# Score products of a chunked RWKV-7 stage: 64-row matmuls on alternating array halves in place of block-diagonal factors

## The chip, the cores and the metric

One Trainium2 chip, all 8 of its cores (two dies of four). Each core runs the same program on data of its own. The metric is device time in microseconds (us) of the slowest core, for one execution of the whole program; lower is better.

## What is computed

An inference step of a two-layer encoder: layer A is RWKV-7 time mixing, layer B a sliding-window attention, each followed by an output projection, a layer norm and a gated embedding. The change is in layer A alone. Its reference is a scan over time, per head of 64 values:

```python
def step(S, inp):
    r_t, w_t, k_t, v_t, kk_t, a_t = inp
    sa = jnp.einsum('bhvk,bhk->bhv', S, -kk_t)
    S = (S * w_t[:, :, None, :] + sa[..., None] * (kk_t * a_t)[:, :, None, :]
         + v_t[..., None] * k_t[:, :, None, :])
    return S, jnp.einsum('bhvk,bhk->bhv', S, r_t)
```

The kernel does this in chunks of 128 time steps. For each of 16 heads it needs 128x128 matrices of inner products over the head's 64 values: factor A with factor B (this triangular matrix is then inverted), A with K, and, where outputs are wanted, R with B and R with K. These are the score products.

## The kernel before

The program runs in stages, one after the other: a1 makes the factors of 17 tiles (16 tiles of 128 prompt rows and a tile with the core's 16 sample rows) and writes them to HBM; a2 makes values and gates; a3 is the chunk stage; then come an output stage, the attention stage b, and a second output stage. Nothing of one stage overlaps the next.

Stage a3 (`phase_a3`) is a loop of 18 steps on five engines that are written out apart and meet in semaphores. In step t, TensorE inverts the matrix of tile t in six levels (`level`, lines L1335, L1345, L1347; the sample tile has three), and fills four slots in each level with other work, from the table that `plan(t)` makes: slot 0 and 1 after the first products of the two groups of 8 heads, slot 2 and 3 after their second products. Into the slots go

- the chain of tile t-1: `sa` (L1421) and `p` (L1439, L1440) for all tiles; `rs` (L1397, L1398) and `o` (L1428, L1382) as well for the last four tiles, 13 to 16, which `full` names because this core's outputs are read there;
- the eight score units of tile t+1, one for each block j of two heads (`scores`, L1305, L1307), and their transposes (`turn`, L1316);
- for tiles 0 to 12 the value projection (`values`, L1453 to L1455), 16 units of three matmuls.

After the levels come the residual products (`correct`, L1362, L1363) with the `x` part of the chain (L1410, L1382) and the correction (L1375).

The factors lie with 128 partitions as two heads of 64 rows each. A score product may not mix the two heads, so one side is loaded as a block-diagonal tensor (`bd_a`, `bd_b`, and `bd_r` for `rs`): 128 partitions x 8 blocks x 256 columns, whose off-diagonal quarters are zero. One unit is then two f32 matmuls with 128 rows and 256 columns. The profiler counts each f32 matmul as two MATMUL records with a weight load each; they are called passes here, so that a unit has four passes. Even and odd j use the two PSUM banks `psc0` and `psc1` (`pch0` and `pch1` for `rs`), and VectorE reads each bank out with one masked multiply (`take_scores` L1657, `take_rs` L1687). GpSimd and ScalarE then make the negative, the f16 copy and its low part (L1601, L1514, L1609).

On VectorE the order in a step is fixed: after each level's two mask products (L1696) come, after level 0, the mix of the value rows (L1680), after level 1 the state update (L1733, L1739) that waits for the last `p`, and after each of levels 0 to 3 two `take_scores`. SyncE holds one queue for all loads; a wait in it holds up every load behind it.

## Time and profile before

| | us |
|---|---|
| median of 3 runs | 2151.2 |
| lowest, highest run | 2149.52, 2253.1 |
| span of the slowest core in the profiled execution | 2144.7 |
| spans of the 8 cores | 2119.6 to 2144.7 |
| TensorE busy | 1850.3 |
| VectorE busy | 1243.2 |
| ScalarE busy | 906.4 |
| GpSimd busy | 601.1 |

The profile gives no time of its own for the profiled execution besides its span; the span lies 6.5 us below the median of the runs, which is what stands around the first and the last instruction. One run of the three, at 2253.1 us, was disturbed, and the median hardly depends on it. Busy time of TensorE counts a matmul from its start to the end of its pipeline, so that it overstates how full the array is; the distance from one start to the next says more.

### The profile page before, as it was taken

The numbers are of one execution on the slowest core, as the hardware profiler recorded it, in microseconds if no ns is written. First come the engines' busy times: TensorE is split into PE (matmuls) and PEld (weight loads), VectorE is DVE, ScalarE is ACT, GpSimd is POOL, SyncE is SP. The second block draws the span as 40 slices with busy tenths as digits, with TensorE's granted clock in tenths as the row PEclk, the third lists the DMA queues.
The fourth block names the chain that finished last, engine by engine and source line by source line (L and its number), as shares of the span: only waits on it lengthen the run. The fifth ranks groups of instructions, "written<-read, shape, count | busy, mean of one in ns | idle before, by whom it ended". The sixth has DMA issues, their size and how long they took to land. (4 is left out here: it accounts for less than half of the span.)

```text
span 2144.7 us, 34427 instructions; the slowest of 8 cores (2119.6 to 2144.7 us)
## 1 busy us (share of the span) xinstructions
PE 1850.3 (86%) x13668; PEld 1348.2 (63%) x13668; DVE 1243.2 (58%) x1985; ACT 906.4 (42%) x1513; POOL 601.1 (28%) x425
## 2 busy tenths in 40 slices
PE   6888898899679499999999999888888599589788
PEld 4555565555345377778777777787777355377544
DVE  6988788877585555565556655645514442245342
ACT  5776676655352244443344444422202232344231
POOL 4444444433244332233223232213201032100010
PEclk8988888899889799999999999998865799698789
DMA  5423222255561622333333322425223620532141
GB/s 168 153 104 114 99 107 104 105 198 173 178 234 70 138 70 71 93 76 71 80 80 74 86 70 61 103 72 138 86 87 108 224 76 20 169 107 69 36 156 34
DMA packets 171675, 228.50 MB, mean 107 GB/s; under 512 B 55942, under 2 KB 96678, under 8 KB 171516
## 3 DMA queue, kind: packets, MB, share of 16 engines
q1 hardware_dynamic: 171516, 226.29, 35.4%
q8 instruction: 110, 1.80, 0.4%
q14 instruction: 49, 0.40, 0.1%
HBM read 164.38 MB, written 61.88 MB: 105 GB/s over the span
## 5 line engine op out<-in xcount | busy, mean ns | idle before, releaser
L1522 ACT CAST a_tu<-a_pm 128x512 f16<-128x512 f32 x198 | 116.8, 590 | 339.7 <-PE a_pu L1347 339.7
L1657 DVE TENSOR_TENSOR a_sc<-a_psc,masks 128x512 f32<-128x512 f32 x136 | 92.3, 689 | 184.7 <-PE a_psc L1307 178.2
L1601 POOL TENSOR_TENSOR a_sc<-a_sc,masks 128x512 f32<-128x512 f32 x68 | 99.4, 1462 | 334.4 <-DVE a_sc L1657 334.4
L756 PE MATMUL a_pk<-a_wk,a_mix_high 128*128 128x512 f32 x272 | 156.5, 575 | 0.0
L1696 DVE TENSOR_TENSOR a_mp<-a_pm,masks 128x512 f16<-128x512 f32 x198 | 129.9, 683 | 45.8 <-PE a_pm L1335 45.6
L1345 PE MATMUL a_pm<-a_tu,a_mp 128*128 128x64 f16 x1584 | 121.6, 194 | 19.5 <-DVE a_mp L1696 18.4
L1345 PEld LDWEIGHTS a_pm<-a_tu,a_mp 128*128 128x128 f16 x1584 | 108.4, 99 | 32.7 <-DVE a_mp L1696 31.4
L1347 PE MATMUL a_pu<-a_mp,a_tu 128*128 128x64 f16 x1584 | 121.1, 194 | 0.0
L1522 ACT CAST a_tu<-a_pu 128x512 f16<-128x512 f32 x198 | 118.5, 598 | 0.0
L1864 POOL TENSOR_TENSOR out_z<-out_z,out_par 128x1024 f32<-128x1024 f32 x7 | 16.6, 2369 | 353.2 <-DVE out_z L1859 353.2
L1453 PE MATMUL a_pch<-wv,a_mix_high 128*128 128x512 f32 x208 | 107.7, 518 | 7.6 <-issue 7.0
L1347 PEld LDWEIGHTS a_pu<-a_mp,a_tu 128*128 128x128 f16 x1584 | 102.4, 98 | 14.8 <-issue 0.6
L1305 PE MATMUL a_psc<-a_bd_b,a_fac_a 128*128 128x256 f32 x272 | 91.2, 418 | 22.9 <-DMA a_bd_a<-factors 21.2
L757 PE MATMUL a_pk<-a_wk,a_mix_low 128*128 128x512 f32 x272 | 108.5, 399 | 0.0
L758 PE MATMUL a_pk<-a_wk_low,a_mix_rough 128*128 128x512 bf16 x272 | 107.2, 394 | 0.0
L517 ACT COPY a_stage<-a_pout 128x512 f32<-128x512 f32 x110 | 63.3, 582 | 69.2 <-PE a_pout L432 68.6
L1710 DVE TENSOR_TENSOR a_ufin<-a_psc,a_tu 128x512 f32<-128x512 f32 x68 | 47.0, 692 | 75.2 <-PE a_psc L1375 75.2
L591 POOL TENSOR_TENSOR a_tw<-a_tw,a_one 128x512 f32<-128x512 f32 x34 | 38.5, 1133 | 170.2 <-ACT a_tw L493 170.2
L1335 PEld LDWEIGHTS a_pm<-a_tu,a_na 128*128 128x128 f16 x1584 | 71.1, 99 | 23.8 <-ACT a_tu L1522 6.8
L1382 PE MATMUL a_pch<-a_tok,a_sc 128*128 128x64 f32 (+1 forms) x544 | 85.2, 284 | 0.0
L1609 POOL TENSOR_TENSOR a_n_low<-a_sc,a_na 128x512 f16<-128x512 f32 x68 | 79.8, 1204 | 16.4 <-PE a_pm L1363 16.4
L1454 PE MATMUL a_pch<-wv,a_mix_low 128*128 128x512 f32 x208 | 82.6, 397 | 0.0
(352 smaller groups left out, 5388.4 us busy)
## 6 DMA issues: line engine op xcount, KB each, us to landing
factors<-a_stage SPq DMA_DIRECT2D x110, 256.0 KB, 2.3
a_wr<-in_a_w_in SPq DMA_DIRECT2D x8, 2048.0 KB, 8.9
a_xs<-in_x_tiles SPq DMA_DIRECT2D x21, 516.0 KB, 4.1
tok_b<-a_bh SPq DMA_DIRECT2D x34, 256.0 KB, 2.1
tok_k<-a_kh SPq DMA_DIRECT2D x34, 256.0 KB, 2.1
a_fac_a<-factors SPq DMA_DIRECT2D x17, 512.0 KB, 4.2
a_bd_b<-factors SPq DMA_DIRECT2D x34, 256.0 KB, 4.5
a_fac_k<-factors SPq DMA_DIRECT2D x17, 512.0 KB, 6.6
```

Source lines behind the costliest of these rows:

```text
L756: nc.tensor.matmul(out, high[:, j, :], w_high[:, j, cols], start=(j == 0), stop=False)
L757: nc.tensor.matmul(out, low[:, j, :], w_high[:, j, cols], start=False, stop=False)
L758: last = nc.tensor.matmul(out, rough[:, j, :], w_low[:, j, cols], start=False, stop=(j == n - 1))
L1305: nc.tensor.matmul(out[:, 0:2 * P], fac_a[t % 2][:, j, :], bd_b[:, j, :, :].rearrange("p e t -> p (e t)"), start=True, stop=True)
L1345: nc.tensor.matmul(pm[g][:, cols].rearrange("p (n c) -> p n c", c=b), mp[l][:, h, :], half_cols(tu_t[:, h, 0, :], b, 0), start=True, stop= ...
L1347: last = nc.tensor.matmul(pu[g][:, cols].rearrange("p (n c) -> p n c", c=b), tu_t[:, h, 0, :], half_cols(mp[l][:, h, :], b, 1), start=True ...
L1382: last = nc.tensor.matmul(pch[j // 4][:, cols], lhsT(h), rhs[0:keys(c), h * HD:(h + 1) * HD], start=False, stop=(i == len(n) - 1))
L1453: nc.tensor.matmul(out, mix_high[:, j, :], wv[:, j, cols], start=(j == 0), stop=False)
L1522: last = nc.scalar.copy(half_cols(tu[t % 2][:, group[g], i, :], b, i), src)
L1601: nc.gpsimd.tensor_tensor(a, a, m["ident"].unsqueeze(1).to_broadcast([P, 4, P]), ALU.subtract).then_inc(nega_ready, 1)
L1657: nc.vector.tensor_tensor(sc[:, 0:2 + t % 2:1 + t % 2, 2 * j:2 * j + 2, :], psc[j % 2][:, :].rearrange("p (i e c) -> p i e c", i=2, e=2), ...
L1696: nc.vector.tensor_tensor(half_cols(mp[l][:, group[g], :], b, 1), pm[g][:, :].rearrange("p (h n c) -> p h n c", h=HH, c=b), mask, ALU.mult ...
```

## The change

`scores` and the `rs` part of `chain` now go through a new function `apart`. It takes blocks j and j+1 together, four heads: for each block, for each of two products and for each half of the rows e, one matmul with 64 rows, 128 weight columns and 128 streamed columns. Even heads (rows 0 to 63) go to bank 0, odd heads (rows 64 to 127) to bank 1. A unit is thus eight matmuls, 16 passes; there are four units for a tile in place of eight. A unit waits until VectorE has read both banks of the unit before it (`j` in place of `j - 1` in the wait). VectorE still makes one multiply for each bank.

The block-diagonal tensors and the memsets that zero them are gone. B and R are loaded as they are (`fac_s`, `fac_r`); A is loaded once instead of twice, into three buffers in turn; its load is issued ahead of those of the other scores' factors and waits for an earlier product (`x_filled`, t in place of t+1). The room for the weights of the output stage is taken from other buffers. The slots of the score units move: 3, 7, 11, 15 in place of 2, 4, .., 16, and 2, 6, 10, 14 in steps with a full chain, where `rs` stands in slots 0, 2, 4, 6 in place of 0 to 7.

```diff
             def load_scored(t):
-                load_apart(bd_b, t, B_, bd_loaded)
-                sp.dma_start(fac_k[:, :, :], io["factors"][rows(t), K_, :, :]).then_inc(bd_loaded, 16)
-                load_apart(bd_a, t, A_, bd_loaded)
+                for dst, g in ((fac_s, B_), (fac_k, K_)):
+                    sp.dma_start(dst[:, :, :], io["factors"][rows(t), g, :, :]).then_inc(scored_loaded, 16)
...
                 wait(sp, o_filled, nth(t) - 1)
-                load_apart(bd_r, t, R_, full_loaded)
...
                     if t + 2 < TILES:
+                        wait(sp, x_filled, t)
+                        load_a(t + 2)
                         sp.wait_ge(sc_filled, (t + 2) * NB)
                         load_scored(t + 2)
                     if full(t):
                         load_full(t)
-                    if t + 2 < TILES:
-                        sp.wait_ge(x_filled, t + 1)
-                        load_a(t + 2)
...
-                wait(pe, sc_taken, t * NB + j - 1)
-                out = psc[j % 2]
-                nc.tensor.matmul(out[:, 0:2 * P], fac_a[t % 2][:, j, :], bd_b[:, j, :, :].rearrange("p e t -> p (e t)"),
-                                 start=True, stop=True)
-                nc.tensor.matmul(out[:, 2 * P:4 * P], fac_k[:, j, :], bd_a[:, j, :, :].rearrange("p e t -> p (e t)"),
-                                 start=True, stop=True).then_inc(sc_filled, 1)
+                wait(pe, sc_taken, t * NB + j)
+                apart(psc, fac_s, fac_a[t % 3], fac_k, fac_a[t % 3], j, sc_filled)
+
+            def apart(banks, first, with_first, second, with_second, j, filled):
+
+                for k in range(2):
+                    for i, (lhsT, rhs) in enumerate(((with_first, first), (second, with_second))):
+                        for e in range(2):
+                            half = slice(e * HD, (e + 1) * HD)
+                            made = nc.tensor.matmul(banks[e][:, (2 * k + i) * P:(2 * k + i + 1) * P], lhsT[half, j + k, :], rhs[half, j + k, :],
+                                                    start=True, stop=True)
+                            if k == i == 1:
+                                made.then_inc(filled, 1)
...
-                    wait(pe, rs_taken, (nth(c) - 1) * NB + j - 1)
-                    apart = bd_r[:, j, :, :].rearrange("p e t -> p (e t)")
-                    nc.tensor.matmul(pch[j % 2][:, 0:2 * P], fac_b[:, j, :], apart, start=True, stop=True)
-                    nc.tensor.matmul(pch[j % 2][:, 2 * P:4 * P], fac_kr[:, j, :], apart, start=True, stop=True).then_inc(rs_filled, 1)
+                    wait(pe, rs_taken, (nth(c) - 1) * NB + j)
+                    apart(pch, fac_r, fac_b, fac_kr, fac_r, j, rs_filled)
...
-        SCORE_SLOTS, FULL_SCORES, TURN_SLOTS = (2, 4, 6, 8, 10, 12, 14, 16), (2, 3, 6, 7, 10, 11, 14, 15), (18, 24)
+        SCORE_SLOTS, FULL_SCORES, TURN_SLOTS = (3, 7, 11, 15), (2, 6, 10, 14), (18, 24)
```

TensorE around the start of level 2 in step 1, before: `a_pm` with `a_na` are the level's first products, `a_psc` a score unit, `a_pch` with `wv` a value unit.

```order
L1347 MATMUL a_pu<-a_mp_7434,a_tu_7432 128x64
L1335 MATMUL a_pm<-a_tu_7432,a_na_7430 128x64 x8
L1305 MATMUL a_psc<-a_bd_b,a_fac_a 128x256
L1307 MATMUL a_psc<-a_bd_a,a_fac_k 128x256
L1335 MATMUL a_pm<-a_tu_7432,a_na_7430 128x64 x8
L1453 MATMUL a_pch<-wv,a_mix_high 128x512
L1454 MATMUL a_pch<-wv,a_mix_low 128x512
```

The same place now (lines behind the diff stand one higher or lower):

```order
L1348 MATMUL a_pu<-a_mp_7433,a_tu_7431 128x64
L1306 MATMUL a_psc<-a_fac_s,a_fac_a 128x128 x2
L1306 MATMUL a_psc<-a_fac_a,a_fac_k 128x128 x2
L1306 MATMUL a_psc<-a_fac_s,a_fac_a 128x128 x2
L1306 MATMUL a_psc<-a_fac_a,a_fac_k 128x128 x2
L1336 MATMUL a_pm<-a_tu_7431,a_na_7429 128x64 x16
L1452 MATMUL a_pch<-wv,a_mix_high 128x512
```

The score work that stood between the first products of the two groups now stands ahead of both, at the end of level 1, and the two groups' first products follow each other at once.

SyncE's queue in one turn of its loop at the start of the stage, before, with the semaphores waited for:

```order
L1209 DMA a_bd_b<-factors 64x8x128 [waits a3_sc_filled]
L1209 DMA a_bd_b<-factors 64x8x128
L1214 DMA a_fac_k<-factors 128x1024
L1209 DMA a_bd_a<-factors 64x8x128 x2
L1204 DMA a_fac_a<-factors 128x1024 [waits a3_x_filled]
```

And now:

```order
L1206 DMA a_fac_a<-factors 128x1024
L1211 DMA a_fac_s<-factors 128x1024 [waits a3_sc_filled]
L1211 DMA a_fac_k<-factors 128x1024
```

The load of A moved ahead of the wait for the scores, and five loads behind that wait became two.

## Rows read from the trace of the kernel before

**Rows 1.** Head of the page, and the granted TensorE clock in 40 slices.
```profile
span 2144.7 us, 34427 instructions; the slowest of 8 cores (2119.6 to 2144.7 us)
...
PEclk8988888899889799999999999998865799698789
```

**Rows 2.** Stretches of stage a3: length, each engine's busy us (instructions), PEclk, DMA, GB/s.
```profile
1014.70:1062.90 48.20, 46.11 (x546) 37.62 (x545) 28.54 (x51) 19.77 (x36) 14.48 (x11) 1.00 0.32 78
1352.60:1394.80 42.20, 35.10 (x498) 31.79 (x498) 26.06 (x43) 16.72 (x32) 12.62 (x11) 1.00 0.42 96
1461.00:1532.50 71.50, 62.56 (x609) 57.90 (x610) 34.86 (x55) 20.44 (x37) 20.01 (x12) 0.83 0.39 104
1598.70:1660.00 61.30, 56.76 (x229) 48.22 (x228) 22.31 (x29) 13.11 (x17) 6.60 (x3) 0.56 0.34 111
```

**Rows 3.** Groups of instructions: busy us, mean ns, idle before and what ended it.
```profile
L1657 DVE TENSOR_TENSOR a_sc<-a_psc,masks 128x512 f32<-128x512 f32 x136 | 92.3, 689 | 184.7 <-PE a_psc L1307 178.2
...
L1305 PE MATMUL a_psc<-a_bd_b,a_fac_a 128*128 128x256 f32 x272 | 91.2, 418 | 22.9 <-DMA a_bd_a<-factors 21.2
```

**Rows 4.** Timeline of TensorE in the attention stage: start us, length us.
```profile
1918.89 1.16 PE L2384 MATMUL b_ps<-b_kT,b_x 64*128 64x128 f32 x8
1919.98 0.66 PE L2340 MATMUL b_pturn<-masks,b_s 128*128 128x128 f32 x4
```

**Rows 5.** The same stretch, weight loads of TensorE (PEld).
```profile
1918.89 0.96 PEld L2384 LDWEIGHTS b_ps<-b_kT,b_x 64*128 64x128 f32 x8 [0.23 <-issue]
...
1920.36 0.97 PEld L2396 LDWEIGHTS b_po<-b_v,b_pT 128*128 128x128 f32 x8
```

**Rows 6.** Timeline of TensorE in the step from 1014.7 us, levels 0 to 2.
```profile
1025.07 0.68 PE L1305 MATMUL a_psc<-a_bd_b,a_fac_a 128*128 128x256 f32 x2
...
1026.49 0.46 PE L1439 MATMUL a_pch<-a_sa,a_tok 128*128 128x128 f32 x2
...
1027.46 0.40 PE L1335 MATMUL a_pm<-a_tu,a_na 128*128 128x64 f16 x8
...
1028.67 0.60 PE L1305 MATMUL a_psc<-a_bd_b,a_fac_a 128*128 128x256 f32 x2
...
1029.54 0.40 PE L1335 MATMUL a_pm<-a_tu,a_na 128*128 128x64 f16 x8
...
1036.20 0.47 PE L1453 MATMUL a_pch<-wv,a_mix_high 128*128 128x512 f32 x1 [0.58 <-issue]
```

**Rows 7.** Timeline of VectorE in the same step.
```profile
1032.74 1.78 DVE L1733 TENSOR_TENSOR a_st<-a_pch,a_st 64x256 f32<-64x256 f32 x4 [1.12 <-PE a_pch L1440]
1034.56 1.39 DVE L1739 TENSOR_TENSOR a_st<-a_st,a_f 64x512 f32<-64x512 f32 x2
1035.98 1.29 DVE L1657 TENSOR_TENSOR a_sc<-a_psc,masks 128x512 f32<-128x512 f32 x2
1037.18 1.28 DVE L1696 TENSOR_TENSOR a_mp<-a_pm,masks 128x512 f16<-128x512 f32 x2
```

**Rows 8.** Timeline of ScalarE in the same step.
```profile
1024.79 1.08 ACT L1527 ACTIVATE a_sa<-a_pch 128x512 f32<-128x512 f32 x2 [4.14 <-PE a_pch L1421]
```

**Rows 9.** Loads issued by SyncE ahead of the first full chain.
```profile
1384.34 1.25 SPq L1209 DMA_DIRECT2D a_bd_b<-factors  x2
...
1397.35 0.43 SPq L1239 DMA_DIRECT2D a_fac_r<-factors  x1
```

**Rows 10.** TensorE at the first `rs` unit, and at the first score unit of the stage.
```profile
1405.73 1.22 PE L1397 MATMUL a_pch<-a_bd_r,a_fac_b 128*128 128x256 f32 x2 [5.61 <-DMA a_fac_r<-factors]
...
716.52 1.19 PE L1305 MATMUL a_psc<-a_bd_b,a_fac_a 128*128 128x256 f32 x2 [21.16 <-DMA a_bd_a<-factors]
```

**Rows 11.** Loads at the start of the stage.
```profile
704.31 0.61 SPq L1214 DMA_DIRECT2D a_fac_k<-factors  x1
704.96 1.29 SPq L1209 DMA_DIRECT2D a_bd_a<-factors  x2
```

**Rows 12.** A stretch of a full step at a low clock, columns as in rows 2.
```profile
1495.00:1513.00 18.00, 17.32 (x122) 16.77 (x122) 2.78 (x5) 3.79 (x8) 1.65 (x1) 0.62 0.00 1
```

More of the change, by code:

```diff
@@ L1054, in phase_a3 @@
         FULL = TILES - PRE
-        fac_k, fac_a = sb("fac_k", [P, NB, P]), [sb(f"fac_a{i}", [P, NB, P]) for i in range(2)]
+        fac_k, fac_s = sb("fac_k", [P, NB, P]), sb("fac_s", [P, NB, P])
+        fac_a = [sb(f"fac_a{i}", [P, NB, P]) for i in range(3)]
         placed = []
-        for n, shape in (("fac_b", [P, NB, P]), ("fac_r", [P, NB, P]), ("bd_r", [P, NB, 2, P]),
+        for n, shape in (("fac_b", [P, NB, P]), ("fac_r", [P, NB, P]),
                          ("sc_r", [P, 2, NH, P]),
@@ L1063, in phase_a3 @@
             place += 4 * int(np.prod(shape[1:]))
-        fac_b, fac_r, bd_r, sc_r, gates, o, tmp = placed
-        bd_a, bd_b = (sb(f"bd_{n}", [P, NB, 2, P]) for n in "ab")
+        fac_b, fac_r, sc_r, gates, o, tmp = placed
+        spare = sb("spare", [P, 2, D])
         dec = [sb(f"dec{i}", [P, 2, NB]) for i in range(2)]
@@ L1124, in phase_a3 @@
         FULL_RS, FULL_SA, FULL_O, FULL_P = (0, 8), (8, 10), (12, 16), (17, 20)
-        SCORE_SLOTS, FULL_SCORES, TURN_SLOTS = (2, 4, 6, 8, 10, 12, 14, 16), (2, 3, 6, 7, 10, 11, 14, 15), (18, 24)
-        rooms = [a[:, :, :, :].rearrange("p j e t -> p (j e t)")[:, i * D:(i + 1) * D] for a in (bd_a, bd_b) for i in range(2)]
-        rooms += [a[:, :, :].rearrange("p j t -> p (j t)") for a in (fac_k, fac_a[1 - T % 2], sc[:, 0, 0:HH, :], sc[:, 0, HH:NH, :])]
+        SCORE_SLOTS, FULL_SCORES, TURN_SLOTS = (3, 7, 11, 15), (2, 6, 10, 14), (18, 24)
+        rooms = [spare[:, i, :] for i in range(2)]
+        rooms += [a[:, :, :].rearrange("p j t -> p (j t)")
+                  for a in (fac_k, fac_s, *(fac_a[i] for i in range(3) if i != T % 3), sc[:, 0, 0:HH, :], sc[:, 0, HH:NH, :])]
         w_src = io["a_w_out"][0].rearrange("(j p) n -> p j n", p=P)
@@ L1230, in load_full @@
                     sp.wait_ge(v_filled, 2 * PRE)
-                    sp.wait_ge(r_zeroed, 2)
+                    sp.wait_ge(r_zeroed, 1)
                     for e in range(2):
@@ L1409, in chain @@
                             pe.wait_ge(s0_loaded, 32)
-                    nc.tensor.matmul(out, fac_a[c % 2][:, j, :], state(c)[:, j, :], start=True, stop=False)
+                    nc.tensor.matmul(out, fac_a[c % 3][:, j, :], state(c)[:, j, :], start=True, stop=False)
                     last = add_heads(c, j, [(lambda h: sc[0:k, 1 + c % 2, h, :], tok[:, 2, :])])
@@ L1471, in plan @@
                 if t > 0 and full(t - 1):
-                    for part, at in (("rs", FULL_RS), ("sa", FULL_SA), ("o", FULL_O), ("p", FULL_P)):
+                    spread(links("rs")[::2], *FULL_RS)
+                    for part, at in (("sa", FULL_SA), ("o", FULL_O), ("p", FULL_P)):
                         spread(links(part), *at)
@@ L1477, in plan @@
                 if t < T:
-                    for j in range(NB):
-                        slots[FULL_SCORES[j] if t > 0 and full(t - 1) else SCORE_SLOTS[j]].append((scores, t + 1, j))
+                    for j in range(0, NB, 2):
+                        slots[(FULL_SCORES if t > 0 and full(t - 1) else SCORE_SLOTS)[j // 2]].append((scores, t + 1, j))
                     spread([(turn, t + 1, q) for q in range(4)], *TURN_SLOTS)
@@ L1499, in step @@
                     correct(t, lambda q: run([(chain, t, "x", j) for j in (2 * q, 2 * q + 1)]))
-            pe.wait_ge(zeroed, 5)
-            for j in range(NB):
+            pe.wait_ge(zeroed, 1)
+            for j in range(0, NB, 2):
                 scores(0, j)
@@ L1793, in step @@
                     finish_y(dve, nc.vector, FULL)
-            for dst in (bd_b, bd_a):
-                for e in range(2):
-                    nc.vector.memset(dst[e * HD:(e + 1) * HD, :, 1 - e, :], 0.0).then_inc(zeroed, 1)
             nc.vector.memset(st_prompt[:, :, :], 0.0).then_inc(zeroed, 1)
```

25 lines of the change are left out of this document (11 added, 14 removed).

## The prediction

> **What bounds the kernel now.** I read the head and the clock slices first [rows 1], then stretches of the chunk stage [rows 2], then one step of it engine by engine [rows 6 to 8]. The stage runs from about 700 to 1660 us of the 2144.7 us span, and nothing outside it is touched. In a typical step of 48.2 us TensorE is busy 46.1 us at a granted clock of 1.00; VectorE has 28.5, ScalarE 19.8 [rows 2]. There are 13 such steps (0 to 12), so TensorE's own work sets the pace there. It isn't alone: the step from 1352.6, which has no value units, still takes 42.2 us with TensorE busy 35.1, so that the chain through VectorE shows as soon as filler is missing. In the full steps (14 to 16, some 66 to 72 us) the clock falls to 0.83, and in the last one to 0.56 [rows 2].
>
> **The price of one unit.** Before, a unit (four passes of 256 columns) holds TensorE for 29.54 - 28.67 = 0.87 us, and a little more where its first weights come late (first two passes 0.68 instead of 0.60 us) [rows 6]. I take 0.9. Its group has 272 records, two for each of 136 units [rows 3].
>
> After, a unit has 16 passes of 64 rows and 128 columns, eight for each half, and replaces two old ones: it must stay under 1.8 us to save anything. The nearest row is the attention stage's: eight such passes, all on one half, hold TensorE from 1918.89 to 1919.98, 1.09 us, with the change of row mode on either side in it [rows 4]. If the two halves work side by side, the new unit costs the same, 1.1 us. If they don't, it costs at most twice that, 2.2, less one entry and exit: 2.0. No row shows passes on alternating halves, so the price is bounded by 1.1 and 2.0, a gain of 0.7 or a loss of 0.2 us for each pair. Neither end is nearer by a row. I take 1.1, because the halves read other rows and the even and odd products go to different banks, so that nothing the trace shows is common to them but the weight loads; that is the first rival.
>
> On this the trace is open: two passes in a row use the same half (an f32 matmul is two), so the other half's weights must be fetched past a waiting matmul. The Trainium skill ("TensorE: Matmul & The Clock Gate", the part on issuing a matmul) says that weight loads are pulled ahead of matmuls when the row groups don't conflict; by that rule a unit costs 1.1 us. No row here shows it.
>
> **A typical step.** On TensorE alone 8 x 0.9 - 4 x 1.1 = 2.8 us leave. Not all of it counts, as I see by walking through the levels.
>
> Level 0: with no score unit in slot 2, TensorE comes to the first `p` before ScalarE has copied `sa` (24.79 + 1.08 = 1025.87) [rows 8]; that unit starts at 1025.9 instead of 1026.49 [rows 6]. `p` (0.97 from 26.49 to 27.46), score unit 1.1, first products 0.24, `p` 0.97, first products, `p`: the second products of level 1 start near 1030.4, against about 1031.1 before, where they waited for VectorE's two masks behind a late score reading. 0.6 to 0.7 is gained.
>
> Levels 1 and 2: VectorE's state update waits for the last `p` and takes 32.74 to 35.98; behind it stand two score readings (1.29) and the first mask product (0.68), which TensorE's next second products need: 32.74 to 37.9 [rows 7]. The change leaves this chain as it is and only lets it start 0.6 us earlier. The score units taken from slots 6 and 8 were cover for it, and for ScalarE's copy that the value units wait for (0.58 idle before 1036.20 [rows 6]). So of the first four old units' gain, 4 x 0.9 - 2 x 1.1 = 1.4, only 0.6 is paid out; the other 0.8 becomes waiting.
>
> Levels 2 and 3: value units (some 0.8 us each) fill the slots. The new unit in slot 11 must be read in two pieces (1.3), a first-block product and the mask product follow (another 1.3), and meanwhile TensorE has three value units and two lots of first products, 2.8 us: just enough. Here 1.4 is paid in full. Levels 4 and 5 keep no score unit.
>
> Sum 2.0 us a step, 26 for the 13. The bounds are 0.6 and 2.8 at a unit of 1.1.
>
> **Step 13** has no value units, so a score unit lies in VectorE's chain itself: one reading more behind the unit, one unit of 0.9 fewer ahead. About 1.3 us less.
>
> **The loads.** At the first full chain the score loads start at 1384.34, `fac_r` is issued at 1397.35 [rows 9], and TensorE waits 5.61 us, to 1405.73, for it [rows 10]. Between stand 0.5 MB each of B, K, A and of R twice, B and K again, and the sample state. A (now issued before the wait for the scores) and the second R are gone: 2.75 of 3.75 MB are left, and the pieces are rows of 4 KB in place of 512 B. In proportion 21.4 us become 15.7, to 1400.0; the wait all but ends. I take 5.5 us. The triple buffer makes the early load of A free: what it waits for is a step old. The second such wait in the last step is for `tok_v`, which nothing shortens.
>
> At the start of the stage TensorE waits to 716.52 for `bd_a` [rows 10], which was issued 704.96 behind `fac_k` at 704.31 [rows 11]. Now three loads of 0.5 MB are the last, issued by about 704: 4.5 us less. But the first four units have nothing beside them: each waits for both banks to be read (two readings of 0.69 us [rows 3] and the way there and back), 1.1 + 1.6 at full clock, 3.7 at half. The eight old ones, two banks in turn, took about 10 us; the new ones some 12.5. Net 2 less.
>
> **Full steps 14 to 16.** `rs` has eight units too, so TensorE loses 16 x 0.9 - 8 x 1.1 = 5.6 us a step. But VectorE has in each of levels 0 and 1 two mask products, four `rs` and two score readings, 8 x 0.65 = 5.2 us, more than TensorE then has beside them (4.6), and every second `rs` unit waits until the one before it is read. The rest of such a step hangs on the normalisation and the copies. I take 2 us a step, 6 in all; the ends are -2 and 5.6. In the last step only `rs` is left, at a clock of 0.56 [rows 2], bare as at the start: 4 x 3.7 = 14.8 against 11.3 us before at half clock, nothing at full. I take a loss of 2.
>
> **Sum.** 26 + 1.3 + 5.5 + 2 + 6 - 2 = 38.8. Against the profiled span 2144.7 + 6.5 around it, which is the median 2151.2: **2112 us**, 1.8% less.
>
> **Rivals.**
> 1. *The halves take turns.* What speaks for it: in the attention stage, eight weight loads for 128 streamed columns last 0.96 us and eight for 64 columns 0.97 [rows 5]. The pace is thus that of the loads, not of the streaming, and the change doubles the loads. If only one load runs at a time, a unit is 2.0 us. A typical step then loses 0.7 (0.1 in level 1, the rest where the two late units are longer than VectorE's cover): +9; step 13 +1.4; full steps +3 each (8 x 0.2 and more waits for the readings), +9; the last +7; start +1; loads -5.5. Together +22: 2173. The Trainium skill ("TensorE: Matmul & The Clock Gate", LDWEIGHTS) says that a load's time goes by columns, whatever the rows: by that rule alone half-height loads are no cheaper, and the unit is 2.0 unless they overlap.
> 2. *Overlap in part*, a unit of about 1.5: halfway, 2140.
> 3. *The clock.* In the full steps a stretch ran at a mean of 0.62 over 18 us [rows 12], some 13.5 us at half speed, after waits of about 1 us for VectorE and ScalarE. If the new waits in level 2 (0.8 us beyond the 0.58) bring that into every typical step, each loses half of 13.5, 6.7 us: 13 x 6.7 = 87, on 2112 makes 2199, slower than before by over 2%. It decides from the point where TensorE's gaps lower the clock; the step from 1352.6 speaks against it, with 7 us idle and a clock of 1.00 [rows 2].
> 4. *VectorE's chain costs less than I think*, since the level's waits partly lay there already: 2.8 in typical steps and 4 in the full ones: -55, 2096. That is the likeliest case's own low end.
>
> **How the numbers follow.** The likeliest case, side by side, gets 0.57 (2095 to 2127); in part 0.13 (2127 to 2155); in turns 0.25 (2155 to 2190); the clock 0.05. From 2095 to 2178 holds 8 in 10: it leaves out 0.04 below, a part of the second case's upper end and the clock. Over 2% from 2151, about what a measurement of this kernel tells from no change, means below 2108 or above 2194. Of the side-by-side case I put 0.2 below 2108, where fewer of the waits appear; above 2194 stand the clock case and a bad end of taking turns, 0.05. Within: 0.75.
>
> **What would show it.** A unit from its first pass to the next instruction: 1.1 or 2.0 us. Typical steps 46.2 us apart instead of 48.2, and 48.9 if the halves take turns. An idle time of about 0.5 us before the first `p` and of 1 us or so before the second products of level 2 for VectorE. The wait for `fac_r` gone, stage a3's first pass 4 to 5 us sooner after its loads begin. Wrong would be a unit much over 1.3 us, clock slices of less than 1.00 in typical steps, or full steps that grow.

## The result and the profile after

| | before | after |
|---|---|---|
| median, us | 2151.51 (4 runs) | 2131.76 (4 runs) |
| lowest, highest run, us | 2149.52, 2253.1 | 2127.54, 2137.76 |
| span of the slowest core, profiled execution, us | 2144.7 | 2133.5 |
| spans of the 8 cores, us | 2119.6 to 2144.7 | 2104.7 to 2133.5 |
| mean granted clock of the cores | 0.895 to 0.907 | 0.877 to 0.890 |

The ratio is 0.9914, with a 95% interval of 0.9888 to 0.994. The kernel became 19.7 us faster, where 39 were forecast. In some runs the cores of one die kept a lower clock and the time was longer; ratios, and the medians of the experiments below, leave these runs out, and in the profile of `halves_late`, where cores 4 to 7 were so disturbed, the stage took as long on them as on the others (995.9 and 995.4 us).

The head of the page after, with TensorE, the clock slices and the DMA line (to be read against [rows 1]):

```profile
span 2133.5 us, 35585 instructions; the slowest of 8 cores (2104.7 to 2133.5 us)
...
PE 1817.2 (85%) x14217; PEld 1335.9 (63%) x14340; DVE 1234.7 (58%) x1981; ACT 905.6 (42%) x1513; POOL 599.8 (28%) x424
...
PEclk9888888899969699999999999877855799698789
...
DMA packets 133999, 217.56 MB, mean 102 GB/s; under 512 B 54998, under 2 KB 56822, under 8 KB 133836
```

The packets fell from 171675, 228.50 MB. TensorE is busy 33 us less than the 1850.3 us of before, and yet only half of the forecast arrived. The clock slices show where to look: the flat stretch of the typical steps still reads 9, but at its end stands 8778557 where [rows 1] have 9988657, and that stretch is the late steps and what follows.

**The unit.** One score unit of a typical step, TensorE (start, length, line, tiles, rows*columns, shape; xN passes in the row):

```profile
1035.52 0.49 PE L1306 MATMUL a_psc<-a_fac_s,a_fac_a 64*128 64x128 f32 x4
1035.85 0.39 PE L1306 MATMUL a_psc<-a_fac_a,a_fac_k 64*128 64x128 f32 x4
1036.07 0.39 PE L1306 MATMUL a_psc<-a_fac_s,a_fac_a 64*128 64x128 f32 x4
1036.29 0.39 PE L1306 MATMUL a_psc<-a_fac_a,a_fac_k 64*128 64x128 f32 x4
1036.61 0.50 PE L1452 MATMUL a_pch<-wv,a_mix_high 128*128 128x512 f32 x1
```

From 1035.52 to the next instruction at 1036.61 are 1.09 us for 16 passes, to the hundredth the price of eight one-half passes in [rows 4]. Four passes start every 0.22 us, two on each half. The halves work side by side.

**A typical step.** The idle times of TensorE in one typical step on which the change bears (in brackets: idle before the row, and what ended it):

```profile
1022.26 0.49 PE L1438 MATMUL a_pch<-a_sa,a_tok 128*128 128x128 f32 x2 [0.22 <-ACT a_sa L1527]
...
1031.12 0.47 PE L1452 MATMUL a_pch<-wv,a_mix_high 128*128 128x512 f32 x1 [0.49 <-issue]
...
1033.70 0.20 PE L1346 MATMUL a_pm<-a_tu,a_mp 128*128 128x64 f16 x1 [0.95 <-DVE a_mp L1697]
```

These are the waits that were forecast, at the forecast places: ScalarE's `sa` ahead of the first `p` (0.22 us; forecast about 0.5), the copy ahead of the value units (0.58 before), and VectorE's masks ahead of the second products of level 2 (0.95 us; forecast "1 us or so"). Two more, 0.71 us ahead of the first `sa` and 0.27 ahead of the residual products, are the same before and after. Added up over the step, TensorE is idle for 2.85 us instead of 2.09, so 0.76 us of the 2.8 that leave TensorE became waiting; the forecast had 0.8. 500 us of typical steps on core 0, before and after (columns as in [rows 2]):

```profile
800.00:1300.00 500.00, 478.91 (x5632) 389.00 (x5628) 295.91 (x527) 205.19 (x375) 148.79 (x102) 1.00 0.31 78
```

```profile
800.00:1300.00 500.00, 470.21 (x6205) 391.41 (x6247) 305.72 (x552) 214.12 (x391) 158.14 (x109) 1.00 0.23 67
```

The clock is 1.00 in both; VectorE, ScalarE and GpSimd get more done in the same 500 us, because the steps follow each other at 46.2 us instead of 48.3.

**The loads.** The start of the stage after (SPq: DMA issued by SyncE), and the first chain with `rs`, TensorE:

```profile
715.42 1.90 ACT L1588 CAST a_mp<-masks 128x2048 f16<-128x2048 f32 x1 [7.28 <-PEq L183]
...
716.52 0.42 SPq L1211 DMA_DIRECT2D a_fac_k<-factors  x1
...
722.60 0.80 PE L1306 MATMUL a_psc<-a_fac_s,a_fac_a 64*128 64x128 f32 x4 [15.10 <-DMA a_fac_k<-factors]
...
726.10 0.80 PE L1306 MATMUL a_psc<-a_fac_s,a_fac_a 64*128 64x128 f32 x4 [1.42 <-DVE a_sc L1657]
...
1386.06 0.49 PE L1306 MATMUL a_pch<-a_fac_r,a_fac_b 64*128 64x128 f32 x4 [0.81 <-ACT a_xs L1527]
...
1389.54 0.49 PE L1306 MATMUL a_pch<-a_fac_r,a_fac_b 64*128 64x128 f32 x4 [1.50 <-DVE a_sc_r L1688]
...
1395.84 0.49 PE L1306 MATMUL a_pch<-a_fac_r,a_fac_b 64*128 64x128 f32 x4 [1.31 <-DVE a_sc_r L1688]
...
1406.86 0.49 PE L1427 MATMUL a_pch<-a_st,a_fac_r 128*128 128x128 f32 x2 [1.92 <-ACT a_sa L1527]
```

The wait of 5.61 us for `fac_r` [rows 10] is gone. It was the longest of the eight cores' waits; their mean was 4.2 us. In its place stand 0.81 us for ScalarE, then 1.50 and 1.31 us ahead of every second `rs` unit, which now waits until both banks are read. The bare units at the stage's start come 3.50 us apart (722.60, 726.10), forecast 3.7.

**The late steps.** Steps 13 to 17 after, one row each and then the whole (core 6, the slowest; columns as in [rows 2]):

```profile
1339.90:1385.10 45.20, 37.16 (x534) 34.98 (x530) 25.82 (x44) 16.64 (x33) 10.33 (x8) 0.85 0.44 135
1385.10:1458.50 73.40, 61.82 (x675) 59.35 (x672) 33.91 (x54) 18.16 (x35) 13.38 (x9) 0.75 0.20 66
1458.50:1524.30 65.80, 53.95 (x679) 51.40 (x677) 35.63 (x56) 20.41 (x38) 19.98 (x12) 0.84 0.22 73
1524.30:1594.50 70.20, 54.31 (x448) 49.61 (x444) 20.21 (x34) 10.77 (x22) 8.51 (x4) 0.69 0.23 72
1594.50:1666.70 72.20, 43.56 (x208) 39.18 (x208) 27.59 (x36) 12.60 (x18) 6.58 (x3) 0.50 0.31 102
1339.90:1666.70 326.80, 250.81 (x2526) 234.53 (x2522) 143.15 (x222) 78.58 (x141) 58.79 (x36) 0.71 0.27 86
```

The same of before: step 13, the last step and the whole (core 7, the slowest):

```profile
1357.70:1399.90 42.20, 35.10 (x502) 31.79 (x499) 26.06 (x43) 16.72 (x33) 10.35 (x8) 1.00 0.50 112
...
1611.00:1678.00 67.00, 44.50 (x176) 38.29 (x176) 28.14 (x36) 12.77 (x18) 6.60 (x3) 0.55 0.33 110
1357.70:1678.00 320.30, 256.57 (x2304) 232.31 (x2300) 144.23 (x222) 78.95 (x141) 58.88 (x36) 0.78 0.36 99
```

The five steps grew by 6.5 us on these cores although TensorE has 5.8 us less of busy time in them; the granted clock is 0.71 instead of 0.78. As the clock has two levels, 2 x (1 - clock) x length is the time at the lower one (1.2 GHz): 141 us before, 190 after. In step 13, 1.00 became 0.85; this is the core with the largest fall, and in the mean of the eight cores 1.7 us at the lower clock became 7.7. The last step ran at 0.50 from end to end. Its beginning, TensorE, before and after:

```profile
1611.64 1.19 PE L1397 MATMUL a_pch<-a_bd_r,a_fac_b 128*128 128x256 f32 x2 [0.68 <-issue]
...
1618.09 0.61 PE L1397 MATMUL a_pch<-a_bd_r,a_fac_b 128*128 128x256 f32 x2
...
1622.96 5.87 PE L1421 MATMUL a_pch<-a_xs,a_ufin 16*128 16x64 f32 x32 [0.88 <-DVE a_sc_r L1687]
```

```profile
1595.17 0.80 PE L1306 MATMUL a_pch<-a_fac_r,a_fac_b 64*128 64x128 f32 x4 [0.68 <-issue]
...
1599.27 0.80 PE L1306 MATMUL a_pch<-a_fac_r,a_fac_b 64*128 64x128 f32 x4 [2.02 <-DVE a_sc_r L1688]
...
1606.18 0.80 PE L1306 MATMUL a_pch<-a_fac_r,a_fac_b 64*128 64x128 f32 x4 [1.38 <-DVE a_sc_r L1688]
...
1609.72 7.05 PE L1420 MATMUL a_pch<-a_xs,a_ufin 16*128 16x64 f32 x32 [1.47 <-DVE a_sc_r L1688]
```

Eight old units took 11.3 us and were on the higher clock by the fifth (0.61 instead of 1.19 us for two passes); four new ones take 14.55, with a wait between each two, and the clock never rises, so that the state products behind them take 7.05 instead of 5.87 us.

### The profile page after: what moved, and what is told of

Same layout as the page of the kernel before. It is cut to its first block and busy times, and to the rows that moved or that the text cites. A ratio compares the mean times of both kernels' runs of the same rounds, so it can differ in the third digit from the quotient of the medians.

```text
span 2133.5 us, 35585 instructions; the slowest of 8 cores (2104.7 to 2133.5 us)
## 1 busy us (share of the span) xinstructions
PE 1817.2 (85%) x14217; PEld 1335.9 (63%) x14340; DVE 1234.7 (58%) x1981; ACT 905.6 (42%) x1513; POOL 599.8 (28%) x424
## 5 line engine op out<-in xcount | busy, mean ns | idle before, releaser
L1657 DVE TENSOR_TENSOR a_sc<-a_psc,masks 128x512 f32<-128x512 f32 x136 | 87.6, 686 | 145.1 <-PE a_psc L1306 114.3
L1452 PE MATMUL a_pch<-wv,a_mix_high 128*128 128x512 f32 x208 | 102.9, 494 | 6.5 <-issue 5.9
L758 PE MATMUL a_pk<-a_wk_low,a_mix_rough 128*128 128x512 bf16 x238 | 94.5, 397 | 0.0
L517 ACT COPY a_stage<-a_pout 128x512 f32<-128x512 f32 x110 | 63.3, 582 | 72.4 <-PE a_pout L432 71.8
L1711 DVE TENSOR_TENSOR a_ufin<-a_psc,a_tu 128x512 f32<-128x512 f32 x68 | 47.0, 692 | 77.1 <-PE a_psc L1376 77.1
L595 POOL TENSOR_TENSOR a_tw_low<-a_tw,a_tw_high 128x512 fp32r<-128x512 f32 x34 | 57.1, 1681 | 93.0 <-ACT a_tw_high L502 93.0
L1383 PEld LDWEIGHTS a_pch<-a_tok,a_sc 128*128 128x128 f32 (+1 forms) x544 | 81.5, 215 | 1.8 <-issue 1.8
## 6 DMA issues: line engine op xcount, KB each, us to landing
a_wr<-in_a_w_in SPq DMA_DIRECT2D x8, 2048.0 KB, 10.8
```

Source lines behind the costliest of these rows:

```text
L758: last = nc.tensor.matmul(out, rough[:, j, :], w_low[:, j, cols], start=False, stop=(j == n - 1))
L1383: last = nc.tensor.matmul(pch[j // 4][:, cols], lhsT(h), rhs[0:keys(c), h * HD:(h + 1) * HD], start=False, stop=(i == len(n) - 1))
L1452: nc.tensor.matmul(out, mix_high[:, j, :], wv[:, j, cols], start=(j == 0), stop=False)
L1657: nc.vector.tensor_tensor(sc[:, 0:2 + t % 2:1 + t % 2, heads, :], psc[e][:, :].rearrange("p (k i c) -> p i k c", k=2, i=2), masks, ALU.mul ...
```

## The parts of the stage, by kernel

The next table is worked out from the traces, as a mean over the eight cores of one profiled execution of each kernel, in us. A step ends with VectorE's last correction of its tile (`ufin`, L1711 after). The last step goes on to the first instruction of the output stage on TensorE. *First pass* counts from the stage's first cast (715.42 above) to the first score pass. *Lower clock* is the time at 1.2 GHz within steps 13 to 17.

| kernel | first pass | steps 1-12 | step 13 | 14 | 15 | 16 | 17 (last) | 13-17 | lower clock | stage |
|---|---|---|---|---|---|---|---|---|---|---|
| before | 13.3 | 579.8 | 43.0 | 69.0 | 65.7 | 71.0 | 65.5 | 314.2 | 133 | 969.9 |
| after | 8.5 | 555.6 | 43.6 | 70.3 | 69.2 | 70.5 | 71.9 | 325.5 | 182 | 951.7 |
| changed_again | 8.7 | 556.0 | 44.7 | 69.5 | 70.1 | 70.6 | 71.8 | 326.7 | 186 | 953.6 |
| halves_in_blocks | 8.7 | 575.6 | 47.2 | 84.9 | 85.6 | 77.3 | 73.1 | 368.1 | 270 | 1020.3 |
| matmuls_alone | 13.3 | 556.0 | 44.5 | 71.2 | 70.1 | 72.4 | 72.0 | 330.2 | 187 | 961.7 |
| pairs_typical_steps | 13.2 | 555.0 | 43.0 | 70.4 | 65.0 | 70.2 | 65.3 | 313.9 | 133 | 944.1 |
| rs_as_before | 13.1 | 555.3 | 43.3 | 71.6 | 73.1 | 69.9 | 64.9 | 322.8 | 157 | 953.4 |
| halves_late | 8.0 | 556.9 | 49.8 | 70.9 | 95.4 | 80.8 | 70.4 | 367.3 | 259 | 995.6 |
| late_filler | 8.0 | 557.0 | 45.3 | 68.9 | 70.6 | 68.4 | 71.4 | 324.6 | 146 | 951.6 |
| late_filler_64_rows | 8.5 | 556.0 | 46.3 | 74.6 | 77.3 | 71.9 | 71.6 | 341.7 | 181 | 968.4 |
| typical_pairs_fewer_loads | 9.9 | 556.7 | 43.4 | 70.5 | 65.9 | 69.6 | 65.5 | 314.9 | 135 | 943.7 |
| typical_pairs_again | 9.8 | 555.6 | 43.2 | 69.1 | 66.8 | 69.1 | 66.3 | 314.6 | 133 | 942.3 |
| best | 9.9 | 555.7 | 43.3 | 66.6 | 66.1 | 70.4 | 64.7 | 311.1 | 126 | 939.0 |

The rest of the span carries noise of its own: the stages ahead of this one, whose code no kernel touches, lay between 704.7 us (before) and 710.7 (after). So the stage's column is the one to compare in single executions, and ratios of several runs are given beside it.

## The experiments

### The changed kernel once more

No edit; five rounds beside the two faster versions below.

> The changed kernel once more, unaltered, beside the two below on the same chip. Both theories: 0.989 to 0.994 of the kernel before, stage a3 of 952 us in the mean of the cores.

Median 2134.45 us, ratio 0.9924 (0.9899 to 0.9949). The gain is about 17 to 20 us, and the late steps are again the long ones (326.7 us, 186 of them on the lower clock).

### Halves in blocks: the order of the passes inside a unit

```diff
-                for k in range(2):
-                    for i, (lhsT, rhs) in enumerate(((with_first, first), (second, with_second))):
-                        for e in range(2):
+                for e in range(2):
+                    for k in range(2):
+                        for i, (lhsT, rhs) in enumerate(((with_first, first), (second, with_second))):
```

> The changed kernel with one thing altered: within a unit all eight passes of the even heads' half come first, then the eight of the odd heads' half, so that only the passes at the seam can lie side by side. Theory 1 (the halves really work side by side, and this is what makes a unit 1.09 us long in the changed kernel): a unit becomes 1.9 to 2.0 us, a typical step 48.5 to 49 us instead of 46.2, and the time 2131 plus 12 x 2.5 = about 2160 us, less what the last steps win from a busier TensorE. Rival (the unit is short because 64-row passes are cheap in whatever order): unit 1.1 us, time within 5 us of 2131.

Median 2202.4 us, ratio 1.0252 (1.0204 to 1.03): the same 16 passes, slower than before the change. One unit, TensorE, core 3:

```profile
1041.73 0.48 PE L1306 MATMUL a_psc<-a_fac_s,a_fac_a 64*128 64x128 f32 x2
1042.05 0.38 PE L1306 MATMUL a_psc<-a_fac_a,a_fac_k 64*128 64x128 f32 x2
1042.27 0.49 PE L1306 MATMUL a_psc<-a_fac_s,a_fac_a 64*128 64x128 f32 x4
1042.50 0.49 PE L1306 MATMUL a_psc<-a_fac_a,a_fac_k 64*128 64x128 f32 x4
1042.83 0.38 PE L1306 MATMUL a_psc<-a_fac_s,a_fac_a 64*128 64x128 f32 x2
1043.05 0.38 PE L1306 MATMUL a_psc<-a_fac_a,a_fac_k 64*128 64x128 f32 x2
1043.37 0.41 PE L1336 MATMUL a_pm<-a_tu,a_na 128*128 128x64 f16 x8
```

The unit takes 1.64 us, not 1.09, so the side-by-side work of the changed kernel does come from the halves in turn; nor is it the 2.0 of two halves one after the other. The two x4 rows tell why: the odd half begins while three of the even half's eight passes are still to start (the single records have odd at 1042.280 and even at 1042.386, 1042.497 and 1042.609; which is which follows from the names and from the rhythm of 0.11 us on each half), and its own last five run alone. The typical step is 47.8 us, 1.6 above the changed kernel's. But the larger loss is in the late steps, 43 us above the changed kernel, 270 of 368 us on the lower clock.

### The matmuls alone, with the old loads

The kernel before, with the new passes, slots and waits for all tiles, but reading their halves from `bd_a`, `bd_b`, `bd_r`:

```diff
-                wait(pe, sc_taken, t * NB + j - 1)
...
+                    wait(pe, sc_taken, t * NB + j)
+                    apart(psc, ((fac_a[t % 2], bd_b), (fac_k, bd_a)), j, sc_filled)
...
+                            made = nc.tensor.matmul(banks[e][:, (2 * k + i) * P:(2 * k + i + 1) * P], lhsT[half, j + k, :], rhs[half, j + k, e, :],
...
-                    wait(pe, rs_taken, (nth(c) - 1) * NB + j - 1)
+                    wait(pe, rs_taken, (nth(c) - 1) * NB + j)
+                    apart(pch, ((fac_b, bd_r), (fac_kr, bd_r)), j, rs_filled)
```

> The kernel before, with all its loads and its block-diagonal tensors, but with the new units, slots and waits: each product reads its own 64-row block out of the block-diagonal tensor. It is the change without its loads. Theory 1 (the matmuls give 2 us in each typical step, and the loads give 4.8 us at the start of the stage and 5.6 us at the wait for the R factors): steps of 46.2 us, the first pass 13 us after the stage begins and not 8.5, a wait for the R factors of some 5 us or more in step 14, time 2137 to 2142 us. Rival (the loads are worth nothing since the time they free at the end is given back to the clock): within 3 us of 2131.

Median 2140.0 us, ratio 0.997 (0.9943 to 0.9997). Against the changed kernel the stage is 10.0 us longer: 4.8 in the first pass, 4.7 in the late steps. The sum is what was forecast for the loads (4.5 and 5.5), but only its first part is shown to be theirs. The wait for `fac_r` ahead of the first `rs` unit is 2.5 us in the mean of the cores here and 0.8 in the changed kernel, which makes 1.7 of the 4.7 us, and step 14, in which it lies, is 0.9 us longer. The rest stands in steps 13, 15 and 16, whose lengths vary by several us from core to core. The late steps are long here too, so it isn't the loads that lengthen them.

### Pairs in the typical steps only

The same, with `paired(t)` true for tiles 0 to 13 alone; scores of tiles 14 to 16 and all of `rs` as before:

```diff
+def paired(t):
+
+    return t <= PRE
...
+                if paired(t):
+                    wait(pe, sc_taken, t * NB + j)
+                    apart(psc, ((fac_a[t % 2], bd_b), (fac_k, bd_a)), j, sc_filled)
+                    return
```

> The kernel before with the new units for the scores of tiles 0 to 13 alone, which are made up to step 12; steps 13 to 17, and all loads, are as before. Theory 1 (12 typical steps win 2.05 us each, and the late steps of the changed kernel lose 10 us by their units): 2151.5 - 25 = 2126 us, faster than the changed kernel although it lacks the lighter loads; steps 14 to 17 last 69, 66, 71 and 66 us, with half-clock times of 17, 14, 44 and 56 us as before. Rival (the late steps are longer in the changed kernel by chance of the clock, not by their units): steps 14 to 17 as long as in the changed kernel, about 2136 us.

Median 2125.1 us, ratio 0.9907 (0.9876 to 0.9937): with none of the saved loads it is as fast as the whole change. Steps 13 to 17, core 1:

```profile
1339.80:1655.00 315.20, 250.96 (x2303) 226.63 (x2299) 144.40 (x222) 79.16 (x141) 58.86 (x36) 0.79 0.36 101
```

The clock is back at 0.79, and the five steps are 313.9 us in the mean, as before the change (314.2). Between this kernel and the one above only the late pairs differ: they cost 330.2 - 313.9 = 16.3 us. All eight cores agree on the sign (310.7 to 317.2 us here, 325.0 to 338.8 there). The lower clock doesn't come over from the typical steps.

### Score pairs everywhere, `rs` as before

The edit of the matmuls alone without its `rs` part.

> The kernel before with new units for the scores of all tiles, but rs products as before (block-diagonal, 128 rows, eight units in two banks in turn), and all loads as before. Theory 1 (64-row passes lower the clock where TensorE isn't filled with value units, whichever product they belong to): half-clock times in steps 14 to 17 lie between those with only typical pairs (19, 13, 44 and 56 us) and those with all pairs (28, 27, 48 and 72 us); step 17, which has only rs, is back at 64 to 66 us; time 2129 + 4 to 8 = 2133 to 2137 us. Rival (the rs units and their waits for both banks are the whole loss): 2129 us.

Median 2136.1 us, ratio 0.9976 (0.9943 to 1.0008). The 16.3 us split: the late score pairs cost 322.8 - 313.9 = 8.9, of which 8.1 are step 15's; the `rs` pairs add 330.2 - 322.8 = 7.4, and of that 7.1 are the last step's (64.9 against 72.0). In the last step nothing but `rs` changed, and there the lower clock holds from the first pass to the last only with `rs` in pairs. On the last step all cores agree (64.0 to 67.3 us against 71.3 to 72.9). The even split as a whole rests on one profiled execution of each kernel: the ratios, 0.9976 here and 0.997 with `rs` in pairs too, don't show the second part.

### The late units in one-half pieces

The changed kernel, with the scores of tiles 14 to 16 and all `rs` as eight units of one half each, two banks in turn, in the slots and with the waits of before. This takes away the wait for both banks but also the side-by-side work:

```diff
-                wait(pe, sc_taken, t * NB + j)
+                wait(pe, sc_taken, t * NB + j - split(t))
...
+                es, j = ((j % 2,), j - j % 2) if one else (range(2), j)
...
-                        for e in range(2):
+                        for e in es:
...
-                    wait(pe, rs_taken, (nth(c) - 1) * NB + j)
-                    apart(pch, fac_r, fac_b, fac_kr, fac_r, j, rs_filled)
+                    wait(pe, rs_taken, (nth(c) - 1) * NB + j - 1)
+                    apart(pch, fac_r, fac_b, fac_kr, fac_r, j, rs_filled, True)
```

> The changed kernel with its loads, but in the late part (scores of tiles 14 to 16 and all rs products) eight units in place of four: each has the products of one half of the rows, eight passes into one bank, in the slots and with the waits of the kernel before, so that a bank is read while the other is filled. Typical steps as in the changed kernel. Theory 1 (what was lost in the late steps comes from units that leave TensorE waiting and so at the lower clock): half-clock time in steps 14 to 17 falls from 29, 27, 47 and 72 us to 15, 14, 44 and 56, and the time to 2131 - 10 to 14 = 2117 to 2121 us. Rival (the late steps are bound by VectorE and the normalisation, whatever the units are): 2131 us, within 4.

Median 2190.8 us, ratio 1.0206 (1.015 to 1.0263): a miss, and the most telling run. 40 us of step 14, from 13.6 us after its start, core 0 of this kernel and core 0 of before:

```profile
1390.00:1430.00 40.00, 40.00 (x267) 38.21 (x267) 9.85 (x16) 6.86 (x13) 4.18 (x3) 0.50 0.00 1
```

```profile
1415.00:1455.00 40.00, 36.72 (x463) 33.92 (x461) 20.95 (x34) 14.77 (x28) 9.20 (x7) 1.00 0.16 50
```

TensorE is busy 40.00 of 40.00 us and has the lower clock throughout; before, with 3.3 us idle in the same part of the step, it had 1.00. Idle time alone thus doesn't set the clock. What differs is the kind of pass: 64 rows on one half and 128 streamed columns, in place of 128 rows and 256 columns; this run doesn't separate the two.

Nor does the kind of pass settle it by itself. On the other seven cores the same step 14 took 62.5 to 77.6 us, with 3 to 38 us at the lower clock, against 95.3 and 78 on core 0. In step 15 all eight cores had it: 93.3 to 96.9 us, 72 to 81 of them at the lower clock.

The last step answers a second question, since `rs` has the waits of before in it. The whole step on core 3:

```profile
1628.90:1700.20 71.30, 47.14 (x209) 43.24 (x209) 27.77 (x36) 12.46 (x17) 6.60 (x3) 0.50 0.30 105
```

The only wait between its eight `rs` units is one of 0.45 us, and still the clock never rises, where with 128-row units it rose by the fifth. In the mean the step is 70.4 us, against 65.5 before and 71.9 with pairs. So in this step the wait for both banks isn't what keeps the clock down.

### Filler in the late steps, at 128 and at 64 rows

The changed kernel, with each level of steps 13 to 16 computing its first products three times more (f16, 48 passes, into two banks that are overwritten afterwards; 21 such blocks, 1008 passes):

```diff
                     fill(g)
+                if t >= PRE:
+                    for _ in range(3):
+                        for h in range(NH):
+                            nc.tensor.matmul(pu[h // HH][:, (h % HH) * HD:(h % HH + 1) * HD].rearrange("p (n c) -> p n c", c=b), na[t % 2][:, h, :],
+                                             half_cols(tu_t[:, h, 1, :], b, 1), start=True, stop=True)
```

and the same with the operands cut to their first 64 rows:

```diff
-                            nc.tensor.matmul(pu[h // HH][:, (h % HH) * HD:(h % HH + 1) * HD].rearrange("p (n c) -> p n c", c=b), na[t % 2][:, h, :],
-                                             half_cols(tu_t[:, h, 1, :], b, 1), start=True, stop=True)
+                            nc.tensor.matmul(pu[h // HH][:, (h % HH) * HD:(h % HH + 1) * HD].rearrange("p (n c) -> p n c", c=b), na[t % 2][0:HD, h, :],
+                                             half_cols(tu_t[0:HD, h, 1, :], b, 1), start=True, stop=True)
```

> The changed kernel with extra work that nobody waits for: in steps 13 to 16, between the first and the second products of each level, TensorE repeats the first products of all 16 heads three times into a bank that is free there (48 f16 matmuls with 128 rows, some 1.4 us a level). The result isn't altered. Theory 1 (the late steps lose by the clock, which falls when TensorE is lightly used): half-clock time in steps 14 to 16 falls by 10 us or more in sum, and the steps are no longer than in the changed kernel although TensorE has some 24 us more to do; time 2125 to 2135 us. Rival (the waits and VectorE bound them, the clock only follows): half-clock time as before or steps longer by most of the filler, 2140 to 2155 us.

> As the run with the late filler, but each filler matmul takes rows 0 to 63 of its operands alone (what it writes is overwritten, so the result isn't altered). Same number, same columns, same length of each. Theory 1 (what counts for the clock is how many rows the passes have, as the late steps with one half at a time suggest, where TensorE was busy 40 us of 40 at a clock of 0.50): the clock isn't raised, or falls, half-clock time in steps 14 to 16 is 20 us or more above that of the 128-row filler, and the time is 2150 us or more. Rival (only the time that TensorE is busy counts): within 5 us of the 128-row filler.

Medians 2134.7 (ratio 0.9963, 0.9932 to 0.9994) and 2150.8 us (1.0023, 0.9983 to 1.0064). Steps 13 to 17, core 0 of the first and of the second:

```profile
1326.20:1649.70 323.50, 264.61 (x3535) 249.47 (x3531) 142.87 (x222) 78.62 (x141) 58.87 (x36) 0.77 0.28 88
```

```profile
1335.90:1679.80 343.90, 287.12 (x3534) 269.12 (x3530) 143.05 (x222) 78.61 (x141) 58.87 (x36) 0.73 0.26 82
```

With some 1000 passes more the first kernel's late steps are as long as the changed kernel's (324.6 and 325.5 us) and spend 36 us less on the lower clock: the work is paid for by the clock that it brings. The second has the same count of passes, half as high; it spends 35 us more on the lower clock than the first and takes 17 us longer. The streams are nearly equal: in step 13 of core 0, at a clock of 1.00 in both, a block of 48 passes takes 1.41 and 1.42 us. Only the change of row mode comes on top, about 0.1 us before and after a block, where no wait hides it; it makes that step 45.5 us instead of 44.9. At that price it is some 2 us of the 17 (an estimate, 0.6 us for each of three steps and a half). So the rows of a pass matter. As a remedy the filler is none: it gives back what it gains, and by its ratio it is not faster than the changed kernel (0.9914 and 0.9924).

### Towards the best version

Two steps on top of the pairs in typical steps. First, no `bd_a` for those tiles, K's product taking its half from `fac_a`:

```diff
-                load_apart(bd_a, t, A_, bd_loaded)
+                if not paired(t):
+                    load_apart(bd_a, t, A_, bd_loaded)
```

> The kernel with new units for tiles 0 to 13 alone (late steps as in the kernel before), and besides without the load of block-diagonal A for these tiles: the product of K takes its rows from the A that is loaded anyway. Theory 1 (of the changed kernel's loads, those at the start of the stage are worth some 4 us, since the first pass there waits for the last load): first pass some 9 us after the stage begins instead of 13, time 2129 - 4 = 2125 us. Rival (the start is bound by something else): 2129 us.

> The kernel with new units for tiles 0 to 13 alone and without their load of block-diagonal A, once more. Theory 1 (the new units belong where value units keep the clock up, and nowhere else): stage a3 of 944 us, 8 us under the changed kernel, ratio to the kernel before about 0.988. Rival: no measurable difference to the changed kernel.

The ratio is 0.9901 (0.9868 to 0.9934), and again 0.989 (0.9858 to 0.9922). The medians are 2120.4 and 2121.8 us. The first pass comes 3.3 us sooner (9.9 against 13.2). The wait for `fac_r` stays; on the slowest core, TensorE:

```profile
1388.90 1.22 PE L1419 MATMUL a_pch<-a_bd_r,a_fac_b 128*128 128x256 f32 x2 [6.21 <-DMA a_fac_r<-factors]
```

Second, a semaphore of its own for `fac_r`, for which only `o` waits, since the old `rs` reads `bd_r`:

```diff
-                    sp.dma_start(dst[:, :, :], io["factors"][rows(t), g, :, :]).then_inc(full_loaded, 16)
+                    sp.dma_start(dst[:, :, :], io["factors"][rows(t), g, :, :]).then_inc(facr_loaded if g == R_ else full_loaded, 16)
...
-                        pe.wait_ge(full_loaded, 80 * nth(c))
+                        pe.wait_ge(full_loaded, 64 * nth(c))
...
+                        pe.wait_ge(facr_loaded, 16 * nth(c))
```

> The same, and the load of the plain R factors has a semaphore of its own, for which only the o products wait, so that the first rs unit of step 14 needs no longer wait for the last of the loads. If the wait of some 5 us there ends with that load alone, 1 to 2 us less than the run above (0.9875); if the loads ahead of it are as late, no change.

Median 2121.3 us, ratio 0.9879 (0.9856 to 0.9902). The first `rs` unit, TensorE, core 3:

```profile
1396.05 1.09 PE L1420 MATMUL a_pch<-a_bd_r,a_fac_b 128*128 128x256 f32 x2 [2.41 <-DMA a_fac_kr<-factors]
```

The wait for `fac_r` became one of 2.41 us for `fac_kr`. In the mean of the cores the wait was 5.1 and 4.3 us in the two executions above and is 3.1 here, so 1 to 2 us are gained by it. Step 14 went from 70.5 and 69.1 to 66.6 us. The stage is 939.0 us, 12.7 under the changed kernel's; in the medians of the same chip it is 2121.3 against 2134.5. Against the step before it the medians (2121.8) can't tell; in single traces the stage is 3 to 5 us shorter, part of which may be the clock.

## Why the prediction was half right

Term by term, from the table of parts:

| term | forecast | measured |
|---|---|---|
| first pass of the stage | -4.5 | -4.8 |
| step 0 with the bare units | +0.5 | -0.4 |
| steps 1 to 12 | -24 | -24.2 |
| step 13 | -1.3 | +0.6 |
| step 14 with the wait for `fac_r` | -7.5 | +1.3 |
| steps 15 and 16 | -4 | +3.0 |
| last step | +2 | +6.4 |
| sum | -38.8 | -18.1 |

**Right.** The price of a unit: 1.09 us measured, 1.1 forecast. The prediction chose it between bounds of 1.1 and 2.0 that no row told apart, so the argument held, but it was a choice. Halves in blocks shows that the alternation is what brings it. The Trainium skill ("TensorE: Matmul & The Clock Gate", Part 3, on the mechanism) says that weight loads are pulled ahead when the row groups differ; the trace agrees with its 1.09 us for 16 passes. The walk through the levels of a typical step gave 2.0 us where a count of TensorE's work alone gave 2.8: measured 2.0 to 2.1, with the waits that make the difference at the places named. The stage's start behaved as worked out, 4.8 us sooner against 4.5 forecast, and step 0 with the bare units came out 0.9 us better.

**Wrong: the terms for the full steps 14 to 16 (2 us each), for step 13 (1.3) and for the last step (a loss of 2).** Together with the load term of 5.5 us in step 14 they were to give 10.8 us and took 11.3. The full steps grew, 205.7 us in sum to 210.0, which the prediction had named as a sign of being wrong. The waits were seen rightly (every second `rs` unit waits for a reading; the last step's four units take 14.55 us, worked out as 14.8 at the lower clock), but everything around them was costed at the clock that the steps had before. The clock was the thing that moved: 182 us at the lower level instead of 133. Each us at it delays TensorE's work by up to half a us, so 49 us can cost up to 24.5, and the shortfall is 10.8 + 11.3 = 22.1. The load term was too large besides: it was read on the slowest core, whose wait for `fac_r` was 5.61 us, while in the mean of the cores the wait went from 4.2 to 0.8 us, a gain of 3.4. For the last step the prediction even took the mean of a start at the lower clock (+3.5) and one at the higher (0); after the change there is no such mean, since the bare `rs` pairs of that step never leave the lower one.

The runs show that the late pairs are the cause (16.3 us come and go with them, in single traces about equally in scores and `rs`) and that the loads and the typical steps are not. The filler at two heights shows that the rows of the passes act on the clock. That the clock is what costs the time is shown for the 64-row filler, where little else differs. For the pairs themselves it is argued from the sizes above. A pair also streams less through the array than the two units that it replaces (16 passes of 64 rows and 128 columns for eight of 128 and 256), and whether it acts on the clock by its height, by its shorter streams or by both was not tested. How the 16.3 us divide between the clock and the wait for both banks stays open: in the last step the clock stays low without that wait too, but elsewhere the run that took the wait away lost far more to the clock than the pairs did, and the filler that brought the clock back took TensorE's time for itself.

**The rivals.** The halves don't take turns, and the unit overlaps fully, so rivals 1 and 2 fall, though the time of 2131.8 lies in the band of the second: a right time for a reason that isn't there. Rival 3 had the right kind of loss, in the wrong place and with a trigger that doesn't suffice. It looked for the clock where TensorE is full, with value units of 128 rows between the new ones, and there it stayed at 1.00, but for 6.8 us on two of the eight cores. It spoke of gaps alone as the trigger and took comfort from step 13 of before, which held 1.00 with 7 us idle [rows 2]; with the pairs in it that very step fell to 0.85 on one core and below 1.00 on all. Rival 4 is out: the typical steps paid 2.0 to 2.1, not 2.8.

## What to carry to other kernels

Two 64-row matmuls on the two halves of the array, issued in turn, took the time of one (1.09 us for 16 passes on both halves, as for eight on one): use them where other 128-row work keeps TensorE full. In thin stretches look at the granted clock before and after, not at the busy share. In this kernel full-height passes were the better choice there, even ones that multiply zeros. When an edit takes work off TensorE in a stretch whose clock already falls below 1.00, that stretch's terms can't be costed at its old clock.

## What the runs showed of the hardware

- TensorE kept the lower clock for 40.00 us of unbroken work in which 64-row passes on one half alternated with others, and held 1.00 in the same part of the step before, with 3.3 us idle, where all units had 128 rows. The same passes in the same step held it for 3 to 38 us only on the other seven cores. The heights of 1008 otherwise nearly equal filler passes were worth 35 us of the lower clock.
- Passes need not start in the order of the program when they use different halves: in halves in blocks the odd half's first pass starts at 1042.28, ahead of the even half's last three, which the program has before it. The Trainium skill ("TensorE: Matmul & The Clock Gate", Part 3, the mechanism) says that matmuls start and end strictly in order; of the starts the measurement here says otherwise, and it decides. What waits for one half's results should not count on the other half's later matmul.
- f32 passes of 64 rows come two at a time, one on each half, every 0.11 us, at 1.09 us for 16; going into and out of this mode is in that figure.
